# Half a line of room in the weight buffers: the turned groups' weights start 64 bytes in

**Trace summary.** The page is one execution under the profiler, slowest core; times in us unless marked ns, Lnnn a source line. Parts: engine busy times, 40 slices in busy tenths (PEclk is TensorE's granted clock), DMA queues, the critical chain, the costliest instruction groups (busy, mean ns, idle before and its releaser), DMA issues.

```text
span 1607.3 us, 27808 instructions
## 1 busy us (share of the span) xinstructions
PE 1590.6 (99%) x11143; PEld 1348.8 (84%) x11143; DVE 1046.0 (65%) x1600; ACT 906.1 (56%) x1383; POOL 268.8 (17%) x233
## 2 busy tenths in 40 slices
PE   9999999999999999999999999999999999999999
PEld 7888888888888888887777888888887787799997
DVE  6665576766556664588766566655657855869873
ACT  6565455655546654596555456554557632566652
POOL 2221001122101220024031001220040200014320
PEclk9999999999999999999999999999999999999999
DMA  8665565666556666553222347666453312556552
GB/s 281 191 190 186 188 202 177 190 185 193 189 180 206 187 190 192 186 158 96 89 80 93 105 144 224 191 190 196 145 174 118 93 29 93 163 178 184 184 184 92
DMA packets 209250, 261.90 MB, mean 163 GB/s; under 512 B 21803, under 2 KB 145122, under 8 KB 209122
## 3 DMA queue, kind: packets, MB, share of 16 engines
q1 hardware_dynamic: 208834, 259.60, 51.7%
q10 hardware_dynamic: 288, 0.52, 0.1%
HBM read 259.01 MB, written 1.05 MB: 162 GB/s over the span
## 4 chain that ended last, share of the span: by engine, by line
PE 91%; DVE 5%; ACT 2%; issue 1%; DMA 0%; SPq 0%; POOL 0%; DVEq 0%; ACTq 0%
PE acc L491 14%; PE acc L493 13%; PE acc L492 13%; PE acc L524 9%; PE acc L530 6%; PE aux L524 5%; PE tr L524 5%; PE tr L530 3%; PE aux L530 3%; DVE low L464 1%; PE acc L527 1%; PE acc L526 1%; PE aux L491 1%; ACT high L454 1%; PE aux L493 1%
## 5 line engine op out<-in xcount | busy, mean ns | idle before, releaser
L464 DVE TENSOR_TENSOR low<-raw,high 128x1024 fp32r<-128x1024 f32 (+1 forms) x488 | 591.7, 1224 | 346.3 <-ACT high L454 345.5
L454 ACT ACTIVATE high<-raw 128x1024 fp32r<-128x1024 f32 (+1 forms) x488 | 507.8, 1049 | 336.4 <-PE acc L493 170.6
L524 PE MATMUL acc<-xhl,high 128*128 128x512 f32 x640 | 201.3, 396 | 0.0
L491 PE MATMUL acc<-high,xhl 128*128 128x512 f32 (+2 forms) x464 | 190.4, 410 | 1.3 <-DVE low L464 0.5
L491 PE MATMUL acc<-high,hh 128*128 128x512 f32 x472 | 184.9, 392 | 0.0
L493 PE MATMUL acc<-high,hl 128*128 128x512 f32 x472 | 183.8, 389 | 0.0
L492 PE MATMUL acc<-low,hh 128*128 128x512 f32 x472 | 183.7, 389 | 0.0
L493 PE MATMUL acc<-high,xhl 128*128 128x512 f32 (+2 forms) x464 | 178.7, 385 | 0.0
L492 PE MATMUL acc<-low,xhl 128*128 128x512 f32 (+2 forms) x464 | 177.9, 383 | 0.0
L530 PEld LDWEIGHTS acc<-xhl,low 128*128 128x128 f32 x800 | 145.2, 189 | 28.3
L530 PE MATMUL acc<-xhl,low 128*128 128x256 f32 x800 | 158.0, 279 | 0.0
(11 more groups left out here) (526 smaller groups left out, 2734.1 us busy)
## 6 DMA issues: line engine op xcount, KB each, us to landing
raw<-in_ffn_w_gate_up SPq DMA_DIRECT2D x350, 256.0 KB, 3.1
raw<-in_ffn_w_down SPq DMA_DIRECT2D x176, 256.0 KB, 3.0
raw<-in_gdn_w_in SPq DMA_DIRECT2D x96, 256.0 KB, 3.0
raw<-in_ffn_up SPq DMA_DIRECT2D x88, 256.0 KB, 3.1
raw<-in_w_in SPq DMA_DIRECT2D x72, 256.0 KB, 2.9
raw<-in_sc_w_in SPq DMA_DIRECT2D x48, 256.0 KB, 3.1
raw<-in_ffn_down SPq DMA_DIRECT2D x44, 256.0 KB, 2.9
raw<-in_gdn_w_out SPq DMA_DIRECT2D x32, 256.0 KB, 2.9
```

Of the source, the lines that this page charges most:

```text
L454: nc.scalar.activation(high[t % HIGHS][:, 0:n], raw[t % RAWS][:, 0:n], ACT.Copy).then_inc(high_ready, 1)
L464: nc.vector.tensor_tensor(low[t % RAWS][:, 0:n], raw[t % RAWS][:, 0:n], high[t % HIGHS][:, 0:n].bitcast(F32), ALU.subtract).then_inc(low_r ...
L491: nc.tensor.matmul(o, a, wh, start=(k0 + kk == 0), stop=False)
L524: nc.tensor.matmul(o, high[t % HIGHS][:, cols], xhl[:, k0 + kk, :, :].rearrange("p two t -> p (two t)"), start=(k0 + kk == 0), stop=False)
```

**Starting point.**

| what | before |
|---|---|
| median of three executions | 1609.09 us |
| span of the profiled execution | 1607.3 us |
| TensorE matmuls: busy | 1590.6 us (99%) |
| TensorE weight loads: busy | 1348.8 us (84%), mean 188 to 189 ns |
| VectorE / ScalarE / GpSimd busy | 65% / 56% / 17% |
| granted TensorE clock | 1.000 |
| DMA, mean rate | 163 GB/s |
| matmuls of turned groups against high, 512 columns | 640 + 320 + 320 |
| the same in two halves of 256 columns | 320 + 320 |
| matmuls of turned groups against low, 256 columns | 800 + 400 + 400 |
| VectorE subtraction, 128x1024 | mean 1224 ns |
| ScalarE rounding, 128x1024 | mean 1049 ns |

**Task.**

```python
def swiglu(x, w_gate_up, w_down):
    gate, up = jnp.split(x @ w_gate_up, 2, axis=-1)
    return (jax.nn.silu(gate) * up) @ w_down
...
for i in range(DEPTH):
    ff = swiglu(rms_norm(h, g[0]), ffn_w_gate_up[i, 0], ffn_w_down[i, 0])
    h = h + 0.5 * rms_norm(ff, g[1])
    mix = short_conv_mixer(...) if i % 2 == 0 else gated_deltanet_mixer(...)
    h = h + rms_norm(mix, g[3])
    ff = swiglu(rms_norm(h, g[4]), ffn_w_gate_up[i, 1], ffn_w_down[i, 1])
    h = h + 0.5 * rms_norm(ff, g[5])
...
x = x + y @ w_out[l]                      # second block: attention and recurrence, merged
x = x + _conv_ffn(_rms_norm(x, norm_ffn[l]), ffn_up[l], ffn_conv[l], ffn_down[l])
```

**Change tried.** Every raw, low and high buffer gets 16 elements (64 bytes) more, so that it is 4160 bytes long, and what lies behind the sixteen buffers moves by 1024 bytes. Tiles of turned groups are loaded, rounded, subtracted and read from element 16 of their buffers on, all other tiles from element 0. The instructions, their sizes and their order stay the same.

```diff
+HALF_LINE = 16
...
-        raw = [sb(f"raw{i}", [P, ROWS * GW]) for i in range(RAWS)]
-
-        low = [at(f"low{i}", [P, ROWS * GW], raw_at + i * ROWS * GW * 4, F32R) for i in range(RAWS)]
-        high = [sb(f"high{i}", [P, ROWS * GW], F32R) for i in range(HIGHS)]
+        raw = [sb(f"raw{i}", [P, ROWS * GW + HALF_LINE]) for i in range(RAWS)]
+
+        low = [at(f"low{i}", [P, ROWS * GW + HALF_LINE], raw_at + i * (ROWS * GW + HALF_LINE) * 4, F32R) for i in range(RAWS)]
+        high = [sb(f"high{i}", [P, ROWS * GW + HALF_LINE], F32R) for i in range(HIGHS)]
...
+        places = dict.fromkeys(("ffn00_up", "ffn01_up", "ffn10_up", "ffn11_up", "ffn2_up"), (HALF_LINE, HALF_LINE))
+
+        def places_of(t):
+            gi = tiles[t][0]
+            return places.get(groups[gi][0], (0, 0)) if gi in turned_nth else (0, 0)
+
+        def high_cols(t, a, b):
+            o = places_of(t)[0]
+            return high[t % HIGHS][:, o + a:o + b]
+
+        def raw_cols(t, a, b):
+            o = places_of(t)[1]
+            return raw[t % RAWS][:, o + a:o + b]
+
+        def low_cols(t, a, b):
+            o = places_of(t)[1]
+            return low[t % RAWS][:, o + a:o + b]
...
-            dst = raw[t % RAWS][:, 0:kn * n].rearrange("p (k n) -> p k n", k=kn)
+            dst = raw_cols(t, 0, kn * n).rearrange("p (k n) -> p k n", k=kn)
...
-                nc.scalar.activation(high[t % HIGHS][:, 0:n], raw[t % RAWS][:, 0:n], ACT.Copy).then_inc(high_ready, 1)
+                nc.scalar.activation(high_cols(t, 0, n), raw_cols(t, 0, n), ACT.Copy).then_inc(high_ready, 1)
...
-                nc.vector.tensor_tensor(low[t % RAWS][:, 0:n], raw[t % RAWS][:, 0:n],
-                                high[t % HIGHS][:, 0:n].bitcast(F32), ALU.subtract).then_inc(low_ready, 1)
+                nc.vector.tensor_tensor(low_cols(t, 0, n), raw_cols(t, 0, n),
+                                high_cols(t, 0, n).bitcast(F32), ALU.subtract).then_inc(low_ready, 1)
...
-                wh = high[t % HIGHS][:, kk * n:(kk + 1) * n]
-                wl = low[t % RAWS][:, kk * n:(kk + 1) * n]
+                wh = high_cols(t, kk * n, (kk + 1) * n)
+                wl = low_cols(t, kk * n, (kk + 1) * n)
...
-                            nc.tensor.matmul(o, high[t % HIGHS][:, cols], xhl[:, k0 + kk, :, :].rearrange("p two t -> p (two t)"), start=(k0 + kk == 0), stop=False)
+                            nc.tensor.matmul(o, high_cols(t, *cols), xhl[:, k0 + kk, :, :].rearrange("p two t -> p (two t)"), start=(k0 + kk == 0), stop=False)
```

More of the change, by code:

```diff
@@ L521, in turned_products @@
                     for kk in range(kn):
-                        cols = slice(kk * GW + c * P, kk * GW + (c + 1) * P)
+                        cols = kk * GW + c * P, kk * GW + (c + 1) * P
                         if whole:
-                            nc.tensor.matmul(o, high[t % HIGHS][:, cols], xhl[:, k0 + kk, :, :].rearrange("p two t -> p (two t)"), start=(k0 + kk == 0), stop=False)
+                            nc.tensor.matmul(o, high_cols(t, *cols), xhl[:, k0 + kk, :, :].rearrange("p two t -> p (two t)"), start=(k0 + kk == 0), stop=False)
                         else:
-                            nc.tensor.matmul(o[:, 0:SEQ], high[t % HIGHS][:, cols], xh[:, k0 + kk, :], start=(k0 + kk == 0), stop=False)
-                            nc.tensor.matmul(o[:, 0:SEQ], high[t % HIGHS][:, cols], xl[:, k0 + kk, :], start=False, stop=False)
+                            nc.tensor.matmul(o[:, 0:SEQ], high_cols(t, *cols), xh[:, k0 + kk, :], start=(k0 + kk == 0), stop=False)
+                            nc.tensor.matmul(o[:, 0:SEQ], high_cols(t, *cols), xl[:, k0 + kk, :], start=False, stop=False)
                     for kk in range(kn):
-                        cols = slice(kk * GW + c * P, kk * GW + (c + 1) * P)
-                        mm = nc.tensor.matmul(o[:, 0:SEQ], low[t % RAWS][:, cols], xh[:, k0 + kk, :], start=False, stop=(k0 + kk == k - 1))
+                        cols = kk * GW + c * P, kk * GW + (c + 1) * P
+                        mm = nc.tensor.matmul(o[:, 0:SEQ], low_cols(t, *cols), xh[:, k0 + kk, :], start=False, stop=(k0 + kk == k - 1))
                     if k0 + kn == k and c % 2:
@@ L1436, in channel_rows_pe @@
                     for k in range(DC):
-                        wh = high[t % HIGHS][:, k * n:(k + 1) * n]
-                        wl = low[t % RAWS][:, k * n:(k + 1) * n]
+                        wh = high_cols(t, k * n, (k + 1) * n)
+                        wl = low_cols(t, k * n, (k + 1) * n)
                         a, b = (x[:, k, tb * P:(tb + 1) * P] for x in (xh, xl))
```

**Effect.** The kernel needs nearly the same time, 0.46% more.

The changed kernel took 1616.70 us (median of four, 1616.54 to 1617.50) against 1608.92 us, ratio 1.0046 with a 95% interval of 1.0032 to 1.0061. The profiled execution's span grew from 1607.3 to 1614.9 us, by 7.6 us.

A forecast was written before the change was run, and what follows sets the result against it. TensorE was taken to bound the kernel; a possible 1.2 us in turned blocks and nothing in plain groups led to a forecast of no change, 1608.5 us, range 1603 to 1614 us.

The forecast's parts named there:

- TensorE bounds the kernel, and only a pace could move the time: Whole kernel: 91% of the chain that ended last is TensorE's own work; only operand starts changing matmul pace could matter.
- the streaming side does not mind its phase: 280-column group: second row starts 96 bytes past a multiple of 128, yet three matmuls take 0.39 us against 0.38.
- the sum: Turned blocks: 697 ns against 694 from plain pace, some 3 ns; 800 blocks give 2.4 us, shifted half 1.2 us.
- bytes 64 off the old phase occur in half of all tiles: Buffers 4160 bytes apart: tiles off the old phase are even buffers in turned groups, odd ones in plain groups.
- the old pace leaves little to win: Turned blocks run within some 3 ns of what plain matmuls suggest; at most 1.2 us for the shifted half.
- a floor of columns plus 13 ns: Turned blocks: matmuls of 512 columns take 227 ns (213 plus 13), those of 256 take 120 (107 plus 13).
- The rival way to an end on the slow side: Shift doubles 13 ns in half of some 6,500 large matmuls: 42 us slower, 1651 us; chance of slower 0.20.

**Why the prediction was wrong.**

**The cause, stated outright.** TensorE's pace depends on where the streamed operand starts against the stationary one, modulo 256 bytes of a partition. In plain groups (activations stationary, weights streaming) a matmul of 512 columns follows the last one after 227 ns when both start at the same place, and after 233.3 ns when all weights start 64 bytes lower. The kernel before had all buffers 4096 bytes apart and thus the plain weights at the good place. The change made the distance 4160 bytes, so the buffers' starts walk through four places, and plain matmuls went to 231 ns on average: 9.1 us over the plain groups. With the longer buffers alone, and no tile started later, the kernel took 1618.02 us; with the starts of turned tiles moved (weights stationary, activations streaming) and all plain weights brought back to one place modulo 256 bytes, it took 1602.96 us, faster than the 1609.13 us of the kernel before beside it. When `xhl` alone, the activations of most other products than the down products, was moved by 64 bytes, plain products with `xhl` went from 228.9 to 233.4 ns, while the down products, which use `hh` and `hl`, stayed at 227.0.

**Right: TensorE bounds the kernel, and only a pace could move the time.** The change in matmul starts, +9.1 us in plain and -1.2 us in turned groups, sums to 7.9 us, and the span grew by 7.6.

**Wrong, and decisive: "the streaming side does not mind its phase".** By this step the prediction put the plain groups at nothing; they lost 9.1 us. It took the step from a group of 280 columns whose second row starts 96 bytes past the place of the first and kept the same pace. The rows are true, and that group did not change after the change either; but they do not carry over to 512 columns. The 280-column matmuls were uneven in every kernel and averaged 131 to 132 ns in all of them (46 distances, all but one between 122 and 140 ns before), even in the kernel whose activations all lie 64 bytes further on (131.8 ns), whereas 512-column matmuls in the down products repeat 227, 226, 227 ns in the kernel before. Why 280 columns are indifferent stays open.

**The counterexample stood in the profile before.** The second half of the delta rule's output product takes its stationary operand from a region 64 bytes off the weights (addresses of the program: 192 against 128 modulo 256). The timeline of the kernel before:

```profile
949.35 0.40 PE L491 MATMUL acc<-high,gdn_hh 128*128 128x512 f32 x1
...
951.46 0.39 PE L491 MATMUL acc<-high,gdn_hh 128*128 128x512 f32 x1
```

Nine matmuls of 512 columns in 2.11 us are 234 ns each, not 227. These are the shape and line that the sum was about. The first half of the same product, with its operands at one place, is no clean comparison: other products interrupt it, and it averages 230 ns.

**Wrong: "bytes 64 off the old phase occur in half of all tiles".** Counting modulo 128 bytes left the even plain buffers untouched. They slowed as well, to about 231 ns, in part because the period is longer: with all plain tiles at one place modulo 128 but two places modulo 256, plain matmuls were still at 230.6 ns (1618.58 us in all), and with one place modulo 256 at 227.0 ns. The other part is that matmuls right behind a change of place are slow too. In the changed kernel even matmuls whose own two operands start at the same place modulo 256 took 230 ns (283 distances in products of `hh` and `hl`). In the kernel with two places modulo 256, in tiles of twelve such matmuls at equal places, the first four took 230 to 232 ns and the last two 227 (means over 19 tiles). So counting tiles off the old place, modulo whatever, undercounts the matmuls that slow down.

**Half right: "the old pace leaves little to win" in the turned groups.** The prediction allowed them 1.2 us, and they gained 1.2 us, but that is luck, for the sum was another. Pure, the offset is worth 6 to 7 us: with all turned weights 64 bytes off the stream modulo 128, their matmuls took 6.9 us less than before. The prediction assumed a floor of columns plus 13 ns for every matmul, and that floor is itself a matter of place: matmuls of 512 columns that are split into halves of 256 went from 120.2 to 113.9 ns a half. In the changed kernel the distance of 4160 bytes put half of the turned tiles back to a multiple of 128 bytes, and most of the gain was gone.

**The rival way to an end on the slow side named the right place to look and a wrong size.** It had the 13 ns above the columns come from the phase of weights against stream, doubled in half of 6,500 matmuls: 42 us. Those 13 ns are there at equal places too (227 against 213 ns), and a shift adds less: measured are 4.1 ns in the down products (227.0 to 231.1) and 2.2 ns in the plain products of `xhl` (228.9 to 231.1).

**The rules on paper.** The traces show no other engine in the matter: the down products keep 227 ns while ScalarE, VectorE and loads run beside them. The Trainium skill (SBUF — State Buffer, section "SBUF: two separate sides") says that PE never waits on anyone at its SBUF ports. The traces agree as to other engines, but they show that TensorE's own two operands are not indifferent to each other. Matmuls of 512 columns, each with a weight load of its own, follow one another here after 227 to 233 ns at a granted clock of 1.000. The Trainium skill (TensorE: Matmul & The Clock Gate, section "Back-to-back issue gap") gives N / 2.4 + 2.5 ns, 216 ns for 512 columns, as the gap of an isolated matmul and about 131 ns for 512 columns in a sustained stream of weight loads and matmuls, without a term for places in either. The measured pace was slower than both.

**What to carry to other kernels.**

When TensorE's pace bounds a kernel, the length of an allocation is a parameter of the time: here 64 bytes more in each rotating buffer moved the start of every buffer behind the first, and so changed the pace of all groups that use them, not only of those that were to be shifted. For plain float32 products as in this kernel, keep the starts of rotating buffers a multiple of 256 bytes apart, at the place of the activations. If one stage wants an offset, move that stage's tiles or its other operand and leave the rest at one place. To know which place a stage wants, compare distances between starts of equal matmuls over many rows; a second group of the same shape on another region is a free experiment, if nothing interrupts it.

**What the runs showed of the hardware that was not expected.**

- Plain and turned matmuls want opposite things. In plain groups equal places are best (227 ns against 233.3 with the weights 64 bytes lower); in turned groups 64 bytes off is better (blocks of two matmuls of 512 and two of 256 columns: 12 in 8.28 us against 8.36). Both stream against 128 fresh stationary columns each time, and no run shows why they differ.
- The direction may count in plain groups. All weights 64 bytes higher was not tried; with the buffers of the changed kernel, 4160 bytes apart, matmuls with weights 64 bytes higher took 230.0 ns and those 64 bytes lower 232.5 (274 and 419 distances in products of `hh` and `hl`).
- At equal places the pace is regular (227, 226, 227 ns over and over); with buffers 4160 bytes apart the distances scatter between 223 and 242 ns without a repeating order.
- The regular pace takes some matmuls to settle. The plain products of `xhl` in the kernel before averaged 228.9 ns because other products often interrupt them: from the eleventh matmul behind an interruption on, they too took 226.7 ns.
- The next matmul's weight load begins 2 to 4 ns after a matmul's start in the down products, before the change and after it, and lasts 186 to 193 ns as a rule, so by the trace the load of the next stationary columns runs while the current ones stream past. That the two reads get in each other's way is a possible explanation; no run tests it or shows the unit in which it happens, and this stays open.
